# A third buffer for the normalized v, an earlier join, and v of two tiles by row blocks with casts on Pool, in a hybrid mLSTM and gating block

### Which function is being tuned?

```python
h = modulate(rmsnorm(x, norm1_g), sh1, sc1)
z = h @ w_in
qk, v_a, o_a, u_b, v_b, mg_pre, if_pre = jnp.split(z, cuts, axis=-1)
...
hA = mlstm_bidirectional(qh, kh, vh, gates)      # branch A, 4 heads of 256
hA = hA * lax.rsqrt(jnp.mean(hA * hA, axis=-1, keepdims=True) + EPS)
y_a = (hA * mh_g) * jax.nn.sigmoid(o_a)
# branch B: spatial_gating
vn = layernorm(gelu(v_b), ln_v_g, ln_v_b).reshape(B, NC, 128, 8, 128)
s = jnp.einsum('gpq,bnqgc->bnpgc', w_s, vn) + b_s.T[None, None, :, :, None]
y_b = gelu(u_b) * s.reshape(B, S, 1024)
mix = sigmoid(gate_a) * y_a + sigmoid(gate_b) * y_b
x = x + g1 * (mix @ w_out)
h2 = modulate(rmsnorm(x, norm2_g), sh2, sc2)
x = x + g2 * (jnp.square(jax.nn.relu(h2 @ w1)) @ w2)
return rmsnorm(x, normf_g)
```

### Which lines change?

Tiles 5 and later take their `vn` buffer from a rotation of three (a sixth buffer is allocated), and no longer the index of their u buffer; from tile 27 on they alternate between two. In the backward-only steps the reciprocal and the join of step t stand ahead of the gated product of step t-1. v of tiles 0 and 1 is computed with the weight chunks as the outer loop (`project_v`). The second halves of weight chunks 5 to 11 are cast by Pool. The order of the loads, and of the small work of the first tiles on all engines, is changed with that.

```diff
+        vn.append(alloc([128, D], BF16))
...
         def bufs(i):
-            return ((2, 3, 4, 1, 0)[i], i % 3, i % 2) if i < TB else (i % 2, i % 2, i % 2)
+            if i < TB:
+                return (2, 3, 4, 1, 0)[i], i % 3, i % 2, (2, 3, 4, 1, 0)[i]
+            return i % 2, i % 2, i % 2, (0, 1, 5)[i % 3] if i < 27 else (0, 1)[(i - 27) % 2]
...
+        def cw_odd(n):
+
+            return dve("cw", n) if n < 5 else pool("cw", n)
...
         def xh_by(i):
-            return dve if i < 2 else pool
+            return dve if i < 1 else pool
...
+            def project_v():
+
+                for i in range(2):
+                    e.wait_ge(*act("hT", i))
+                for n in range(4):
+                    e.wait_ge(*act("cw", n))
+                    e.wait_ge(*cw_odd(n))
+                    for kc in (2 * n, 2 * n + 1):
+                        for i in range(2):
+                            for hh in range(2):
+                                b = BKS[i][hh]
+                                if kc == 0:
+                                    bank_free(b)
+                                ins = e.matmul(bk[b][:, 0:512], hTt(kc, i), wsgu[:, 2 + hh, kc, :], kc == 0, kc == 7)
...
-            for i in range(4):
+            for i in range(3):
                 transpose_x(i)
-            for i in range(3):
-                for hh in range(2):
-                    project(i, 2 + hh, BKS[i][hh])
-            transpose_x(4)
-            for i in range(3, 5):
+            project_v()
+            for i in range(2, 5):
+                if i < 4:
+                    transpose_x(i + 1)
                 for hh in range(2):
                     project(i, 2 + hh, BKS[i % 3][hh])
...
             def norm_v(i):
-                k, kv, ks = bufs(i)
+                kv, k = bufs(i)[1], bufs(i)[3]
...
-                if before(i, 0) is not None:
-                    e.wait_ge(*mix_out_s[k](before(i, 0)))
-                if k > 1:
+                if before(i, 3) is not None:
+                    e.wait_ge(*mix_out_s[k](before(i, 3)))
+                if 1 < k < 5:
                     e.wait_ge(*pe("ada", 7))
                 e.stt(vn[k], gv[kv], st2[:, sb + 15:sb + 16], lbs, ALU.mult, ALU.add).then_inc(dve.up("vn", i))
...
             def gated(i):
-                k, kv, ks = bufs(i)
+                k, kv, ks, kn = bufs(i)
                 e.wait_ge(*act("sg", i, 1))
                 e.wait_ge(*dve("sp", i, 7))
-                e.stt(vn[k], sg[ks], 1.0, gu[k], ALU.add, ALU.mult).then_inc(dve.up("y", i))
+                e.stt(vn[kn], sg[ks], 1.0, gu[k], ALU.add, ALU.mult).then_inc(dve.up("y", i))
...
+                if not F:
+                    den_inv(t)
+                    join(t)
                 if at_step("B", t - 1):
                     gated_h(t - 1)
-                if not F:
-                    den_inv(t)
-                if B:
+                if F and B:
                     join(t)
...
+            def cast_w(n):
+                wi = (n + 1) % 5
+                g, kc = 2 * (1, 0, 2)[n // 4], 2 * (n % 4) + 1
+                e.wait_ge(*wada_in[wi]("w", n))
+                e.tensor_copy(wsgu[:, g:g + 2, kc, :], wad[wi][:, 1024:2048].rearrange("p (g n) -> p g n", g=2)).then_inc(pool.up("cw", n))
...
+            affine_b(3)
+            affine_b(4)
+            cast_w(5)
             root_v(0)
+            cast_w(6)
             root_v(1)
+            cast_w(7)
             root_x(5)
+            cast_w(8)
             root_v(2)
+            cast_w(9)
             root_v(3)
+            cast_w(10)
             root_v(4)
+            cast_w(11)
             affine_b(5)
...
-            for n in (2, 4, 3, 7, 5, 6):
+            for n in (2, 4):
                 load_const(n)
...
-            for i in (2, 3, 4):
-                load_x(i)
-            load_const(1)
-            for n in range(5):
+            load_x(2)
+            load_w(0)
+            load_w(1)
+            load_x(3)
+            load_w(2)
+            load_x(4)
+            for n in range(3, 7):
                 load_w(n)
             load_x(5)
+            load_w(7)
+            load_w(8)
             load_x(6)
-            load_w(5)
-            load_w(6)
+            load_w(9)
+            load_w(10)
             load_x(7)
-            for n in range(7, 12):
-                load_w(n)
+            load_w(11)
+            for n in (3, 7, 5, 6, 1):
+                load_const(n)
```

More of the change, by code:

```diff
@@ L219, in build_program @@
         hx_s = dsig("x_turned", 2)
-        mix_out_s = dsig("mix_out", 5)
+        mix_out_s = dsig("mix_out", 6)
         wst_in = dsig("wst_in")
@@ L684, in project @@
                 e.wait_ge(*act("cw", (7, 3, 11)[g // 2]))
-                e.wait_ge(*dve("cw", (7, 3, 11)[g // 2]))
+                e.wait_ge(*cw_odd((7, 3, 11)[g // 2]))
                 bank_free(b)
@@ L690, in project @@
                 rd[b] = (act, (("gu", "gv", "sg")[g // 2], i, g % 2))
+            def project_v():
[11 more added lines that the diff above has]
+                                ins = e.matmul(bk[b][:, 0:512], hTt(kc, i), wsgu[:, 2 + hh, kc, :], kc == 0, kc == 7)
+                                if kc == 7:
+                                    ins.then_inc(pe.up("pj", i, 2 + hh))
+                                    rd[b] = (act, ("gv", i, hh))
             def spatial(i, r):
-                k = bufs(i)[0]
+                k = bufs(i)[3]
                 e.wait_ge(*dve("vn", i))
@@ L736, in tensor_program @@
             rd.update({0: (dve, ("row", 1)), 1: (act, ("B1b", 0)), 2: (act, ("B1b", 1)), 3: (dve, ("A1b", 0)), 4: (dve, ("A1b", 1)), 5: (act, ("nrow", 2, 0)), 6: (act, ("nrow", 2, 1))})
-            for i in range(4):
+            for i in range(3):
                 transpose_x(i)
-            for i in range(3):
-                for hh in range(2):
-                    project(i, 2 + hh, BKS[i][hh])
-            transpose_x(4)
-            for i in range(3, 5):
+            project_v()
+            for i in range(2, 5):
+                if i < 4:
+                    transpose_x(i + 1)
                 for hh in range(2):
                     project(i, 2 + hh, BKS[i % 3][hh])
-            spatial(0, 0)
             for i in range(TB):
@@ L750, in tensor_program @@
                     project(i, hh, BKS[(5 + i) % 3][hh])
-                if i == 2:
+                if i == 1:
+                    spatial(0, 0)
+                if i == 3:
+                    spatial(0, 1)
+                if i == 4:
                     transpose_x(5)
-                    spatial(0, 1)
-                if i == 3:
                     spatial(1, 0)
-                if i == 4:
-                    transpose_x(6)
-                    spatial(1, 1)
             for i in range(TB):
@@ L761, in tensor_program @@
                     project(i, 4 + hh, BKS[(10 + i) % 3][hh])
-                if i < 3:
-                    spatial(2 + i // 2, i % 2)
+                if i == 0:
+                    transpose_x(6)
+                if i < 4:
+                    spatial((3 + i) // 2, (3 + i) % 2)
             for i in range(TB, NT):
@@ L1055, in scalar_program @@
             scale_x(1)
-            for i in (2, 3, 4):
-                square_x(i)
+            square_x(2)
             for j in range(2):
@@ L1060, in scalar_program @@
                 e.activation(B1b[:, j * 512:(j + 1) * 512], bk[1 + j], AF.Copy).then_inc(act.up("B1b", j))
+            scale_x(2)
             cast_w(0)
+            cast_w(1)
             store_hT(0)
-            scale_x(2)
             store_hT(1)
-            cast_w(1)
-            scale_x(3)
-            scale_x(4)
+            square_x(3)
             cast_w(2)
             store_hT(2)
+            square_x(4)
+            scale_x(3)
             cast_w(3)
-            store_hT(3)
+            scale_x(4)
+            cast_w(4)
             for i in range(TB):
                 gelu_v(i)
-                if i == 0:
+                if i < 2:
+                    store_hT(3 + i)
+                if i == 2:
                     square_x(5)
-                if i == 2:
-                    store_hT(4)
                 if i < 4:
-                    cast_w(4 + i)
-                if i == 3:
+                    cast_w(5 + i)
+                if i == 4:
                     square_x(6)
-                if i == 4:
                     scale_x(5)
-                    square_x(7)
             for i in range(TB):
                 gelu_u(i)
-                if i < 4:
-                    cast_w(8 + i)
+                if i < 3:
+                    cast_w(9 + i)
                 if i == 1:
                     scale_x(6)
-                if i == 2:
+                if i == 3:
+                    square_x(7)
+                if i == 4:
                     store_hT(5)
-                if i == 4:
-                    store_hT(6)
             for i in range(TB):
                 tanh_m(i)
+                if i == 0:
```

(57 more changed lines are left out.)

### Where does the old version spend its time?

One profiled execution on the slowest core, in us unless ns is written; L12 is line 12 of the kernel. 1 busy time (PEld: TensorE's weight loads), 2 busy tenths in 40 slices (PEclk: granted clock), 3 DMA queues, 4 the chain that ended last, 5 costly groups with the idle time before them and its releaser, 6 DMA issues.

```text
span 2279.0 us, 40057 instructions; the slowest of 8 cores (2262.8 to 2279.0 us)
## 1 busy us (share of the span) xinstructions
PE 2149.9 (94%) x14076; PEld 1281.8 (56%) x14076; DVE 1342.4 (59%) x2917; ACT 1004.7 (44%) x2124; POOL 941.1 (41%) x1094
## 2 busy tenths in 40 slices
PE   5898898989999999999988999999999999999996
PEld 1454444446656565656534566666666666666664
DVE  2765666667798889888877344444433444444432
ACT  4544344457666666666655232333322332333331
POOL 1455556514476666666677122222221222222220
PEclk7899999999999999999999999999999999999998
DMA  9545545325544655655678823222122222322200
GB/s 300 174 114 154 125 131 168 107 84 103 118 91 95 146 120 114 144 119 117 145 182 223 223 61 74 71 75 61 43 69 70 75 75 62 74 70 74 66 29 19
DMA packets 237378, 248.77 MB, mean 109 GB/s; under 512 B 143479, under 2 KB 192183, under 8 KB 232254
## 3 DMA queue, kind: packets, MB, share of 16 engines
q1 hardware_dynamic: 226558, 197.67, 31.6%
q0 software_dynamic: 4000, 29.66, 8.4%
q10 hardware_dynamic: 6624, 18.88, 2.9%
HBM read 195.04 MB, written 78.66 MB: 120 GB/s over the span
## 4 chain that ended last, share of the span: by engine, by line
PE 74%; DVE 8%; DMA 5%; POOL 4%; issue 3%; SPq 2%; ACT 1%; ACTq 0%; DVEq 0%; POOLq 0%
PE ps L69 74%; DVE arena L90 6%; POOL arena L86 3%; DMA mix_d<-arena 3%; SPq L116 2%; DVE arena L86 1%; ACT arena L77 1%; POOL arena L81 1%; DMA arena<-w_ada 1%; SPq L121 1%; DMA mixa_d<-arena 0%; DMA arena<-wsT 0%; ACTq L116 0%; DMA arena<-arena 0%; DMA arena<-wq_d 0%
## 5 line engine op out<-in xcount | busy, mean ns | idle before, releaser
L69 PE MATMUL ps<-arena 128*128 128x512 bf16 (+5 forms) x14012 | 2144.7, 320 | 97.4 <-DVE arena L90 43.0
L69 PEld LDWEIGHTS ps<-arena 128*128 128x128 bf16 (+1 forms) x14012 | 1276.9, 98 | 962.0 <-issue 185.7
L86 POOL TENSOR_TENSOR arena<-arena 128x1 f32<-128x1 f32 (+4 forms) x683 | 721.3, 1062 | 1101.8 <-DVE arena L86 507.3
L90 DVE SCALAR_TENSOR_TENSOR arena<-ps,arena 128x256 bf16<-128x256 f32 (+6 forms) x1474 | 582.7, 412 | 623.8 <-ACT arena L77 508.9
L77 ACT ACTIVATE arena<-ps 128x256 f32<-128x256 f32 (+1 forms) x880 | 413.3, 476 | 1014.9 <-PE ps L69 943.4
L77 ACT ACTIVATE arena<-arena 128x257 bf16<-128x257 f32 (+8 forms) x591 | 412.7, 717 | 103.5 <-DVE arena L90 43.9
L90 DVE SCALAR_TENSOR_TENSOR arena<-arena 128x256 bf16<-128x256 f32 (+3 forms) x259 | 272.8, 1054 | 80.7 <-DMA mix_d<-arena 56.5
L77 ACT ACTIVATE arena<-ps,arena 128x256 bf16<-128x256 f32 (+2 forms) x420 | 212.7, 537 | 139.8 <-DVE arena L98 99.6
L86 DVE TENSOR_TENSOR arena<-ps,arena 128x512 bf16<-128x512 f32 (+4 forms) x273 | 158.1, 585 | 142.4 <-PE ps L69 139.3
L81 POOL TENSOR_SCALAR arena<-arena 128x514 bf16<-128x514 f32 (+1 forms) x220 | 146.5, 666 | 207.4 <-DVE arena L90 119.6
L90 DVE SCALAR_TENSOR_TENSOR arena<-arena,ps 128x514 f32<-128x514 f32 x240 | 178.0, 742 | 9.0 <-PE ps L69 7.8
(11 more groups left out here) (14 smaller groups left out, 46.4 us busy)
## 6 DMA issues: line engine op xcount, KB each, us to landing
arena<-x SPq DMA_DIRECT2D x64, 512.0 KB, 6.8
arena<-w_ada SPq DMA_DIRECT2D x8, 2048.0 KB, 10.5
w_d<-w POOLq DMA_DIRECT2D x32, 512.0 KB, 6.0
hf_d<-arena SPq DMA_DIRECT2D x120, 128.0 KB, 2.3
arena<-hf_d SPq DMA_DIRECT2D x120, 128.0 KB, 3.7
out<-arena SPq DMA_DIRECT2D x30, 512.0 KB, 5.2
arena<-w_d ACTq DMA_DIRECT2D x26, 512.0 KB, 7.2
arena<-w_vum SPq DMA_DIRECT2D x12, 1024.0 KB, 16.8
```

The lines of the kernel that those rows point to most:

```text
L69: return self.h.matmul(o, l, r, start=start, stop=stop)
L86: return self.ride(self.h.tensor_tensor(o, a, b, op), last)
L90: return self.ride(self.h.scalar_tensor_tensor(o, a, sc, b, op0, op1), last)
```

### What were the times without the change?

| what | value |
|---|---|
| time, median of 3 runs | 2282.65 us |
| the profiled execution | 2280.57 us, span 2279.0 us |
| TensorE (PE) busy | 2149.9 us, 94% |
| VectorE (DVE) busy | 1342.4 us, 59% |
| ScalarE (ACT) busy | 1004.7 us, 44% |
| GpSimd (POOL) busy | 941.1 us, 41% |
| the chain that ended last | PE 74%, DVE 8%, DMA 5%, POOL 4% |
| DMA into `mix_d` on that chain | 3% |
| idle of DVE's 128x1024 scalar_tensor_tensors | 80.7 us, most of it (56.5) for the store into `mix_d` |
| DVE casts of weights, 128x1024 | 12 |

### What was expected?

TensorE was taken to bound the kernel, with its waiting and reduced clock as what could be saved. Terms of 30, 4 and 3 us, less 2 for new waits, took 2282.65 us to 2248 us, range 2234 to 2265 us.

### Faster or slower?

Faster: a run takes 1.3% less time than it did.

| what | before | after |
|---|---|---|
| time, median | 2283.03 us (4 runs: 2281.22, 2282.65, 2283.41, 2623.49) | 2256.09 us (4 runs: 2241.47, 2246.27, 2265.91, 2266.58) |
| ratio after to before | | 0.9869, interval 0.9821 to 0.9916 |
| the profiled execution | 2280.57 us | 2241.47 us |
| first statistics of v, tile 5 | 125.86 us | 119.25 us |
| first statistics of v, tile 31 | 465.62 us | 424.81 us |

The account below looks back on a forecast made before the run.

Parts of the forecast that it names:

- new waits: Deduction from the summed terms for saved time that turns into new waits: 2 us off 37 us.
- The forecast's mechanism: Tiles 5 to 31: a third buffer removes VectorE's store wait; VectorE is busy some 62 of 100 us, so TensorE becomes the limit.
- that term: Tiles 5 to 31, third buffer for normalized v: 27 us of waits plus part of the clock, 30 us.
- The waiting part: Tiles 5 to 31: TensorE's waits for the spatial product, 26.8 us in seven between 150 and 450 us, vanish; counted as 27 us.
- the clock's loss: Three stretches lose 3.5, 3 and 2 us of full speed to the reduced clock; perhaps 3 us come back.
- The start: Loads reordered behind the eighth weight chunk and v of tiles 0 and 1 begun with first chunks: TensorE reaches u earlier, 4 us.
- The price of a cast on Pool: At the start, a Pool cast is dearer, perhaps near the 2.66 us of a full-tile add, but in its own queue.
- The join: Backward-only steps before channel mixing: earlier join frees the bank, saving part of TensorE's 8.6 us wait for VectorE, 3 us.
- The strongest rival: Seven Pool casts, some 19 us, delay weights, x tiles and roots; VectorE's next link starves TensorE: about 2288 us; no separate chance.

### Why was the prediction right where it was, and where its terms were off?

The forecast was 2248 us, from 2282.65 us, by three terms of 30, 4 and 3 us less 2 for new waits. The median came out at 2256.09 us, 26.9 us less than before. The two runs in which all cores kept their clock took 2241.47 and 2246.27 us, 37 to 42 us less. In the other two, cores 2 and 3 had a mean clock of 0.973 to 0.974, for which the sum had no term, and they took 20 to 25 us more. So the change gave somewhat more than forecast and the clock took part of it back; that the median lies within 8 us of the forecast is in part luck.

**The main cause is the third buffer for the normalized v.** The gated product of a tile is written over its normalized v and stored from there, and with two buffers the normalization two tiles on waited for that store to land, 56.5 us in all on the profiled core. TensorE then had no operand for the spatial product. With the third buffer alone added to the kernel before, the time fell by 34 us (ratio 0.9850), and with all but the third buffer it fell by 8.5 us (0.9963). The forecast's mechanism held: VectorE, busy for 70 of 100 us afterwards, did not become the next limit, and TensorE did.

**What made the wait long is a load ahead of the store.** In the tile stage (100 to 490 us) the 32 stores into `mix_d` of the kernel before took 2.2 us in the median and 10.9 at most to land:

```profile
DMA to landing us min/median/max: 2.0/2.2/10.9
```

The room is short, since VectorE runs the gated product of a tile directly ahead of the normalization that needs its buffer. This one ended at 263.17 us, and the normalization behind it was ready to start 2.4 us later:

```profile
261.94 1.23 DVE L90 SCALAR_TENSOR_TENSOR arena<-arena 128x1024 bf16<-128x1024 f32 x1
```

An ordinary store just fits in that. Every third tile, though, SyncE issues a 2 MB load of `w_ada` ahead of the store. SyncE's issues (SPq) of two such stores and of one load:

```profile
252.23 0.34 SPq L116 DMA_DIRECT2D mix_d<-arena  x1
...
259.81 0.54 SPq L116 DMA_DIRECT2D arena<-w_ada  x1
...
264.43 0.38 SPq L116 DMA_DIRECT2D mix_d<-arena  x1
```

The first store landed in 2.3 us. The load landed 10.2 us after its issue, at 270.0 us. The second store, issued behind the load and 1.3 us after its product was ready, took 7.6 us and landed 2.1 us after the load, and the normalization started at 272.07 us, 6.53 us late. It is the same on all eight cores: of 256 stores 61 were issued while such a load was under way, they landed 1.9 to 4.3 us after it, and 351 of the 382 us for which VectorE waited for stores were for them. With three buffers these stores are as slow, 9.6 us in the median over the eight cores, and on all eight together VectorE waited 15 us. So the buffer hides the landing and does not shorten it. Whether issuing the load behind the store would do as well is not tested.

**The size of that term was 30 us, and on the core that ended last it was 34.** The waiting part, 27 us, was right: the idle time of TensorE in tiles 5 to 31 fell by 26.8 us. The step that failed was that only about 3 us of the clock's loss would come back, where the three stretches it was worked out from (171 to 400 us) showed 8.5 us lost. The same 2237 matmuls took 311.69 us before and 304.50 us with the third buffer alone, so 7.2 us came back, and the granted clock rose from 0.97 to 1.00. On the other cores the stage gave 25 to 33 us. Busy time by stretch in the kernel before, behind a wait of 5.08 us and behind one of 3.27 us (stretch, length, PE, PEld, DVE, ACT, POOL, clock, DMA):

```profile
233.60:238.00 4.40, 4.40 (x14) 1.84 (x15) 4.13 (x10) 0.36 (x1) 0.33 (x1) 0.50 0.12 48
...
353.30:357.00 3.70, 3.70 (x24) 1.81 (x24) 3.60 (x10) 0.60 (x1) 0.00 (x0) 1.00 0.05 16
```

Behind the first the clock was at 1.2 GHz (0.50) and 14 matmuls took 4.40 us; behind the second it was at 2.4 GHz and 24 took 3.70 us, of the same shapes in the same order. It was low for a time also behind the waits of 6.59 and 3.44 us, and not behind those of 3.01 and 2.69 us. With the waits these stretches went too. TensorE: Matmul & The Clock Gate (Part 1) in the Trainium skill says that the clock is gated by how busy the array has been, at half rate or full. By that rule waits can cost more than their length, and the 7.2 us here agree.

The fixed part of a store's landing is not what made it long. DMA: Bandwidth & Descriptors in the Trainium skill (Anatomy of one DMA) puts the fixed cost at about 2.0 us, given there for the GpSimd path. The stores here, 256 KB each on the SyncE path, are near that, with 2.0 us at least and 2.2 in the median; the 5.1 to 10.9 us of every third one are the load ahead of it.

**The start was put at 4 us and gave 6.6 us at tile 5 on the core that ended last, 5.3 us between the medians of the eight cores.** The forecast named both reasons, x tiles and constants loading behind the eighth chunk, and v beginning with the first chunks. With v of tiles 0 and 1 projected tile by tile again and all else kept, tile 5 came at 121.15 us in place of 119.25. So the row blocks made 1.9 us, since work begun 5.2 us earlier ran into the wait for the spatial product, and the rest of the new start 4.7 us, or 3.3 between the medians. No run takes the order of loads and the casts apart.

The price of a cast on Pool missed as well, taken as near 2.66 us from a two-input add. Seven casts took 8.9 us, 1.26 us each, and an unhindered one 1.03. GPSIMD Engine Reference in the Trainium skill (section 3.1) has 1.03 cycles an element for a loop bound by its read and write ports and about 2.6 for a two-input add, at 1.2 GHz. From these, an estimate for 1024 elements without the dispatch is 0.88 and 2.2 us. The trace's 1.03 us for the cast and 2.66 us for the add agree with that order, each somewhat above.

**The join was put at 3 us, and its size held, but not the way to it.** The forecast was that TensorE's wait for VectorE in the backward-only steps, 8.6 us, would shrink because the join frees the bank earlier. It did not: over the eight cores this wait in the steps was 5.7 us in the mean before and 8.2 us after, while the wait for ScalarE fell from 5.6 to 3.6 us. Measured alone the join moved the time by a ratio of 0.9991 (0.9978 to 1.0004), and with it taken out of the changed kernel the time was 2248.85 us. Over 60 cores of eight profiles the steps ended 4.9 us sooner with it and the output 3.1 us sooner. The 1.8 us between these are about the size of a wait of TensorE for a transpose by DMA at the start of the channel mixing, 2.4 us in the mean with the early join (on 21 of 36 cores) and 0.1 without it (on 1 of 24). Through which wait the 4.9 us came is not shown.

**The 2 us for new waits were right in size.** Of 40.8 us gained at tile 31, 39.1 were left when the mLSTM steps stored their first result. On six of the eight cores nothing was lost there, and the mLSTM steps were 1.7 us longer in the median (640.3 us against 638.6). Which waits these are is not shown.

The strongest rival, Pool's casts holding up weights and the stage finding another link, did not come about: Pool's casts took 8.9 us in place of 19, and TensorE was idle 1.3 us in 305.56.

### What carries over to other kernels?

When a result is written over its input and stored from there, the buffer's turn includes the landing of the store. Compare the landing with the room between the instruction that writes the buffer and the one that needs it again (2.4 us here), and do it for the slow stores and not for the median. Here the median, 2.2 us, fitted, and the wait came from every third store, issued behind a large load and landing in 5.1 to 10.9 us. Filter such a landing by the stretch of time, too: over the whole kernel the tile `mix_d` gives 6.9 us in the median and 20.1 at most, since that counts its later loads as well. Price such a wait as TensorE's idle time plus what the lower clock costs behind it, here 7 us on top of 27, though not every wait lowered it. Work that is started earlier brings only what the next wait on the same chain leaves of it: 1.9 of 5.2 us here. And read a stage on all cores, since the one that ends last had the longest waits.

### What did the runs show of the hardware?

A cast on Pool holds up VectorE beside it. The normalization of v (128x1024, two SBUF inputs) took 2.03 us at 78.48 us, where Pool's cast ran from 78.39 us, against 1.27 us before. By form, in the stretch 58:95, first the kernel before and then the changed one (count, busy, mean ns, idle):

```profile
L90 DVE SCALAR_TENSOR_TENSOR arena<-arena 128x1024 bf16<-128x1024 f32 x5 | 6.4, 1271 | 0.0
```

```profile
L90 DVE SCALAR_TENSOR_TENSOR arena<-arena 128x1024 bf16<-128x1024 f32 x5 | 9.2, 1837 | 2.9 <-POOL arena L86 2.9
L94 POOL CAST arena<-arena 128x1024 bf16<-128x1024 f32 x7 | 8.9, 1264 | 0.0
```

The five normalizations took 2.8 us more. SBUF — State Buffer in the Trainium skill (SBUF: two separate sides) says that GpSimd and a VectorE operation with two SBUF inputs hold a shared pair of ports in turn and do not divide its bandwidth. The trace agrees. Each of the five began while a cast was under way, with 0.95, 0.54, 0.95, 0.38 and 0.95 us of it left, and took 0.77, 0.35, 0.76, 0.19 and 0.76 us longer than 1.27 us: each time what was left of the cast, less 0.18 or 0.19 us. All eight cores agree within 0.02 us. A shared bandwidth would have slowed the casts too, and four of these five took 1.03 or 1.04 us, as the one with no such operation beside it did. Three of the five:

```profile
71.91 1.03 POOL L94 CAST arena<-arena 128x1024 bf16<-128x1024 f32 x1
72.40 1.62 DVE L90 SCALAR_TENSOR_TENSOR arena<-arena 128x1024 bf16<-128x1024 f32 x1
...
83.10 1.67 POOL L94 CAST arena<-arena 128x1024 bf16<-128x1024 f32 x1
84.39 1.46 DVE L90 SCALAR_TENSOR_TENSOR arena<-arena 128x1024 bf16<-128x1024 f32 x1
...
88.44 1.03 POOL L94 CAST arena<-arena 128x1024 bf16<-128x1024 f32 x1
88.52 2.03 DVE L90 SCALAR_TENSOR_TENSOR arena<-arena 128x1024 bf16<-128x1024 f32 x1 [0.44 <-POOL arena L86]
```

The cast of 1.67 us is one that was itself held up: a tensor_tensor of 128x1024 had begun on VectorE 0.45 us before it.

A store that SyncE issued behind an unfinished 2 MB load of its own landed after the load. Over all cores of the eight profiles there are 502 such stores, and each landed 1.8 to 4.5 us after the load did.

The cost of the wait with two buffers is not a constant of the kernel, and with three it is gone on nearly every core. The stage took 331.0 to 347.5 us on the cores of the three profiles with two buffers whose clock stayed up, and 305.6 to 305.9 us on 38 of the 40 cores with three buffers; the other two took 308.4 and 310.1 us.
